# Experts: combination and gather between the two halves of the gate and up products; last updates in bank order, stored in four pieces

## The chip, the cores and the metric

The kernel runs on one core of a Trainium2 chip, as one launch. The metric is the device time in microseconds (us). A profile of one execution was taken beside it.

## The reference, cut to what matters

A token sequence of 256 tokens and 1024 features passes through a network of several blocks. The change touches only the last part, a mixture of 32 experts, of which each token takes two:

```python
# h (N,D): top-1 expert group, then top-2 experts inside it; no token dropping
def expert_block(args):
    xi, e = args
    return (jax.nn.silu(xi @ w_gate[e]) * (xi @ w_up[e])) @ w_down[e]   # 1024 -> 512 -> 1024
yb = lax.map(expert_block, (xb, block_expert)).reshape(n_blocks * MOE_BLOCK, d)
y = jax.ops.segment_sum(yb * slot_w[:, None].astype(yb.dtype), slot_tok, num_segments=n + 1)
...
x = x + gate_f * y.reshape(bsz, s, d)      # the last update, then the result
```

All is float32. In front of the experts lie a gated convolution block, dilated attention, two feed-forward blocks, a state-space branch, two attention-like branches and the routing; none of them is touched.

## The kernel before, in words

**Experts.** The kernel visits all 32 experts in order, one step each, written out (a second pass for experts with over 64 tokens exists behind a flag, `If(more == 1)`, and doesn't run here). An expert's weights are 6 MiB: gate and up (1024 x 512 each), and down (512 x 1024). Each expert has up to 64 slots. The step of expert e on TensorE (`moe_step`, from L1387):

1. gate and up: for each of eight blocks k of 128 features, four matmuls with 64 slots as the stationary operand (L1404, L1408), into one bank of `mixp`. After k = 3 the semaphore `half_used` is raised, after k = 7 the semaphore `C`. Ahead of k = 4 TensorE waits for the second half of the weights.
2. combination of expert e - 1 (`moe_combine`, L1374): 16 matmuls with 64 rows, in pairs, which add the expert's result, split in `e_y_hi` and `e_y_lo`, into the sums of all tokens. The sums stay in the four banks of `lin` for all experts; tile m of the output is half m % 2 of bank m // 2.
3. transposes: two of the hidden values `e_hid` (L1420) and two of the selection weights (L1422), which raise `D`.
4. gather (`moe_gather`, L1364): eight matmuls that pick two feature blocks of the tokens of an expert four to seven experts ahead (four experts, a quad, are gathered together, in four parts).
5. down: from the transposed hidden values (L1431), in two column halves, which raises `E`.

**The other engines in a step.** ScalarE takes Silu of the gate (L1853) after `C`, copies the gathered tokens out (`turned_tokens`, L1842), and rounds the down product into `e_y_hi` after `E` (L1858). VectorE multiplies Silu by up into `e_hid` (L2599), copies the transposed result (L2601, raises `dT`, for which down waits), makes the placement matrix and weight of the expert (L2602, L2603) and the selection weights of the next expert (L2570), and then the remainder `e_y_lo` (L2606, raises `yb`, for which the combination waits). Once per quad it makes the selection rows `e_sel` (L2562).

**Weights.** There are three sets of buffers, so expert e takes those of expert e - 3. SyncE issues all loads in order (`load_expert`, `load_third`): the first halves of gate and up after `half_used`, the second halves after `C`, down after `E`, each of expert e - 3.

**The end.** After the last expert `moe_last` adds its result to the sums and raises `y`. VectorE makes eight updates of x in order of m (L2617), and SyncE stores the result in two pieces of 512 KB (L659), each after four updates.

The order on each engine is written out by hand; no planner is at work.

Of the kernel before, what the change touches and what calls it, by code (L numbers as in the profile page):

```python
# [33 lines left out]
KD = D // P  # L34
# [18 lines left out]
QUAD = 4  # L53
# [129 lines left out]
def program(nc, A, out):  # L183
# [3 lines left out]
    with ctx:  # L187
# [7 lines left out]
        x = sb("x", [P, KD, T])  # L195
# [119 lines left out]
        stored = sem("stored")  # L315
        events = {}

        def ev(name):

            if name not in events:  # L320
                events[name] = sem(name)
            return events[name]
# [76 lines left out]
        def weight_slot(it, s):  # L399

            if isinstance(it, int):
# [13 lines left out]
        M = {n: sem(f"moe_{n}") for n in ("gu_loaded0", "gu_loaded1", "gu_loaded2", "d_loaded0", "d_loaded1", "d_loaded2", "sel", "selw", "hgT",  # L415
                                          "act_out", "hid", "dT", "yb", "A", "C", "D", "E", "y", "flag", "placed")}
# [69 lines left out]
        def statbank(n):  # L486

            return stat[:, 2 * (n % 2):2 * (n % 2) + 2, :].rearrange("p a t -> p (a t)")

        def mixbank(n):  # L490

            return mixp[:, 2 * (n % 2):2 * (n % 2) + 2, :].rearrange("p a t -> p (a t)")

        TURNS = ((0, 0), (1, 0), (0, 1), (1, 1))

        def turn_bank(n):
# [9 lines left out]
        def _(sp):  # L506
# [145 lines left out]
            with sp.If(more == 1):  # L652
                for p in range(1, PASSES):
                    with sp.Fori(0, E // 2) as it:
                        for s in range(2):
                            load_expert(ds(it * 2 + s, 1), s, it * 2 + (s - 1 + p * E))
            for half in range(2):
                sp.wait_ge(ev("x_out"), 4 * half + 4)
                sp.dma_start(out[:, 4 * half:4 * half + 4, :], x[:, 4 * half:4 * half + 4, :]).then_inc(stored, 16)  # L659
            sp.wait_ge(stored, 32)  # L660


        @block.tensor
        def _(pe):
# [693 lines left out]
            def moe_gather(quad, part, bank):  # L1358

                for j in range(2):  # L1360
                    k = slice((2 * part + j) * P, (2 * part + j + 1) * P)
                    for c in range(NT):
                        for n, t in enumerate((h_tm_hi, h_tm_lo)):
                            mm = pe.matmul(bank[:, j * T:(j + 1) * T], t[:, c, k], e_sel[:, quad % 2, c, :],  # L1364
                                           start=c == 0 and n == 0, stop=c == 1 and n == 1, skip_group_check=True)
                mm.then_inc(M["A"], 1)

            def moe_combine():

                for j in range(4):  # L1370
                    for part in (e_y_hi, e_y_lo):
                        for half in range(2):
                            m = half * 4 + j
                            mm = pe.matmul(lin[m // 2][:, (m % 2) * T:(m % 2 + 1) * T], part[64 * half:64 * half + 64, j * P:(j + 1) * P],  # L1374
                                           e_place[64 * half:64 * half + 64, :], start=False, stop=False, skip_group_check=True)
                return mm

            pe.wait_ge(M["sel"], 1)
            for part in range(4):
# [7 lines left out]
            def moe_step(it, s):  # L1387

                quad = s // QUAD
                slot, loads = weight_slot(it, s)  # L1390
                pe.wait_ge(M[f"gu_loaded{slot}"], loads * 32 + (16 * (EARLY - 2), 0, 32)[slot])
                first = isinstance(it, int) and it + s == 0
                if not first:
                    pe.wait_ge(M["hgT"], it * 8 + (4 * quad + 4))
                pe.wait_ge(M["hid"], it * 8 + (s + 1))
                for k in range(KD):
                    if first and k % 2 == 0:
                        pe.wait_ge(M["hgT"], k // 2 + 1)
                    if k == 4:
                        pe.wait_ge(panel_loaded[slot], PANEL_LOADS[slot] + (loads * 32 - 32, loads * 32, loads * 48 - 32)[slot])  # L1400
                    lhs = e_hgT[quad][:, k, s % QUAD * SLOTS:(s % QUAD + 1) * SLOTS]
                    for half in range(2):
                        o = mixbank(0)[64 * half:64 * half + 64, :]
                        pe.matmul(o[:, 0:T], lhs, gate_weights(slot, k)[:, half * T:(half + 1) * T], start=k == 0, stop=k == KD - 1,  # L1404
                                  skip_group_check=True)
                    for half in range(2):
                        o = mixbank(0)[64 * half:64 * half + 64, :]
                        mm = pe.matmul(o[:, T:2 * T], lhs, up_weights(slot, k)[:, half * T:(half + 1) * T], start=False,  # L1408
                                       stop=k == KD - 1, skip_group_check=True)
                    if k == 3:  # L1410
                        mm.then_inc(half_used, 1)
                mm.then_inc(M["C"], 1)
                if not isinstance(it, int) or it * 8 + s > 0:
                    pe.wait_ge(M["yb"], it * 8 + s)
                    pe.wait_ge(M["placed"], it * 16 + 2 * s)
                    moe_combine()
                pe.wait_ge(M["hid"], it * 8 + (s + 2))
                pe.wait_ge(M["selw"], it * 8 + (s + 1))
                for j in range(2):
                    pe.transpose(mixbank(1)[:, j * P:(j + 1) * P], e_hid[:, j * P:(j + 1) * P], K["ident"])  # L1420
                for c in range(NT):
                    mm = pe.transpose(mixbank(1)[:, T + c * P:T + (c + 1) * P], e_selw[:, s % 2, c, :], K["ident"])  # L1422
                mm.then_inc(M["D"], 1)
                pe.wait_ge(M["sel"], it * 2 + (quad + 2))
                pe.wait_ge(M["hgT"], it * 8 + (s + 4))
                moe_gather(quad + 1, s % QUAD, statbank(0))
                pe.wait_ge(M[f"d_loaded{slot}"], loads * (48 if slot == 2 else 16))
                pe.wait_ge(M["dT"], it * 8 + (s + 2))
                for k in range(4):
                    for half in range(2):  # L1430
                        mm = pe.matmul(statbank(1)[64 * half:64 * half + 64, :], e_hidT[:, k % 2, k // 2, :],  # L1431
                                       down_weights(slot, k, half), start=k == 0, stop=k == 3, skip_group_check=True)
                mm.then_inc(M["E"], 1)

            def moe_last(e):
                pe.wait_ge(M["yb"], e + 1)
                pe.wait_ge(M["placed"], 2 * e + 2)
                moe_combine().then_inc(M["y"], 1)

            for e in range(E):  # L1440
                moe_step(e // 8, e % 8)
# [442 lines left out]
        def _(dve):  # L1884
# [726 lines left out]
            with dve.If(more == 1):  # L2611
                with dve.Fori(E // 8, NE // 8) as it:
                    for s in range(8):
                        moe_step(it, s)
            dve.wait_ge(M["y"], 1)
            for m in range(KD):
                dve.scalar_tensor_tensor(x[:, m, :], lin[m // 2][:, (m % 2) * T:(m % 2 + 1) * T],  # L2617
                                         mod[:, 5 * KD + m:5 * KD + m + 1], x[:, m, :], ALU.mult, ALU.add)\
                    .then_inc(ev("x_out"), 1)
# [73 lines left out]
```

## Time and profile before

| | us |
|---|---|
| median of three runs | 1529.24 |
| lowest and highest run | 1523.67 and 1532.47 |
| the profiled execution's own time | 1524.76 |
| its span, first to last instruction | 1522.6 |

Over the span TensorE is busy for 1445.0 us (95%), VectorE 765.3 (50%), ScalarE 572.7 (38%) and GpSimd 286.1 (19%). The core read 373.35 MB of HBM, 246 GB/s over the span. Busy time is that of the instructions on an engine; matmuls are pipelined and their ends are modelled, so intervals between starts are safer than their durations. In rows of the timeline the first two numbers are start and duration in us; `x4` is a count of instructions of the form in the row; brackets hold the idle time of the engine before it and what ended it. `moe_low` and `moe_high` are two large memory areas that hold many of the experts' buffers, so the line number tells the operation. In the slices of the page each digit is a tenth of busy share in a fortieth of the span.

### The profile page before, as it was taken

The page shows a single profiled execution, that of the slowest core. Times are in us where ns is not written, and L with a number is a line of the kernel's source. Part 1 is how long each engine was busy: PE and PEld are TensorE (multiplying, and loading weights), DVE is VectorE, ACT ScalarE, POOL GpSimd, SP SyncE. Part 2 cuts the span into 40 slices and gives each one's busy share as a digit, 9 for nine tenths or more (in the row PEclk, how much of TensorE's full clock was granted, in tenths as well). Part 3 has the DMA queues.
Part 4 walks back from the last instruction along what each step waited for, and adds up shares of the span by engine and source line. Part 5 has one row for each costly group of instructions (what it writes and reads, how often), then busy time and mean ns, then how long its engine had stood idle before and what let it go on. Part 6 is the DMA issues. An engine that isn't in the chain of part 4 may idle for free.

```text
span 1522.6 us, 28468 instructions
## 1 busy us (share of the span) xinstructions
PE 1445.0 (95%) x11258; PEld 1208.2 (79%) x11258; DVE 765.3 (50%) x1406; ACT 572.7 (38%) x930; POOL 286.1 (19%) x118
## 2 busy tenths in 40 slices
PE   7988999999989999999999999998999999989896
PEld 5867999999948999998999888998566566555554
DVE  4954888648574888635463546644122222212122
ACT  3255555445354555437663126344111111111111
POOL 0001222212201122225863003772000000000000
PEclk9999999999999999999999999999999999999998
DMA  8684545664443555643543213668999999999995
GB/s 315 238 306 164 166 165 166 196 246 153 153 180 97 186 185 175 212 154 111 181 139 98 84 42 111 207 208 338 427 425 422 427 423 425 427 426 425 424 426 219
DMA packets 72097, 375.82 MB, mean 247 GB/s; under 512 B 8128, under 2 KB 8384, under 8 KB 49984
## 3 DMA queue, kind: packets, MB, share of 16 engines
q1 hardware_dynamic: 72000, 374.43, 65.3%
q8 instruction: 73, 1.20, 0.3%
q14 instruction: 24, 0.20, 0.0%
HBM read 373.35 MB, written 1.05 MB: 246 GB/s over the span
## 4 chain that ended last, share of the span: by engine, by line
PE 61%; issue 19%; SPq 7%; DMA 6%; DVE 5%; ACT 1%; POOL 1%; POOLq 0%; DVEq 0%; ACTq 0%
PE lin L692 9%; PE lin L693 8%; PE lin L694 8%; PE stat L1431 4%; PE mixp L1404 4%; PE mixp L1408 4%; DMA moe_low<-in_experts 4%; SPq L609 4%; PE lin L711 2%; PE stat L1364 2%; PE lin L1374 1%; DMA moe_high<-in_experts 1%; PE stat L692 1%; PE mixp L692 1%; PE mixp L693 1%
## 5 line engine op out<-in xcount | busy, mean ns | idle before, releaser
L692 PE MATMUL lin<-r_hi,w_hi 128*128 128x256 f32 x1464 | 425.4, 291 | 10.5 <-POOL w_lo L1875 5.1
L693 PE MATMUL lin<-r_lo,w_hi 128*128 128x256 f32 x1464 | 415.5, 284 | 0.0
L694 PE MATMUL lin<-r_hi,w_lo 128*128 128x256 f32 x1464 | 415.4, 284 | 0.0
L692 PEld LDWEIGHTS lin<-r_hi,w_hi 128*128 128x128 f32 x1464 | 282.0, 193 | 20.3 <-POOL w_lo L1875 6.7
L693 PEld LDWEIGHTS lin<-r_lo,w_hi 128*128 128x128 f32 x1464 | 282.3, 193 | 0.8
L694 PEld LDWEIGHTS lin<-r_hi,w_lo 128*128 128x128 f32 x1464 | 282.1, 193 | 0.0
L1875 POOL TENSOR_TENSOR w_lo<-ring,w_hi 128x1024 fp32r<-128x1024 f32 x43 | 110.7, 2575 | 560.4 <-ACT w_hi L1478 297.3
L1879 POOL TENSOR_TENSOR w_lo<-ring,w_hi 128x1024 fp32r<-128x1024 f32 x71 | 175.1, 2484 | 191.0 <-ACT w_hi L1472 190.9
L1908 DVE TENSOR_TENSOR w_lo<-ring,w_hi 128x1024 fp32r<-128x1024 f32 x129 | 161.6, 1257 | 85.8 <-ACT w_hi L1478 65.5
L1478 ACT ACTIVATE w_hi<-ring 128x1024 fp32r<-128x1024 f32 x124 | 129.7, 1049 | 57.3 <-PE mixp L694 49.1
L1472 ACT ACTIVATE w_hi<-ring 128x1024 fp32r<-128x1024 f32 x119 | 124.1, 1050 | 34.2 <-PE lin L694 16.7
L2599 DVE TENSOR_TENSOR moe_low<-moe_low,mixp 128x256 f32<-128x256 f32 x32 | 13.5, 422 | 207.7 <-ACT moe_low L1853 207.7
L1853 ACT ACTIVATE moe_low<-mixp 128x256 f32<-128x256 f32 x32 | 12.3, 385 | 221.9 <-PE mixp L1408 221.9
L711 PE MATMUL lin<-h,ring 128*128 128x256 f32 x400 | 89.5, 380 | 3.0 <-DVE h L1939 3.0
L711 PEld LDWEIGHTS lin<-h,ring 128*128 128x128 f32 x400 | 75.0, 190 | 16.4 <-issue 6.7
L2606 DVE SCALAR_TENSOR_TENSOR e_y_lo<-stat,moe_high,e_y_hi 128x512 fp32r<-128x512 f32 x32 | 24.0, 751 | 117.3 <-ACT e_y_hi L1858 117.3
L1431 PE MATMUL stat<-moe_high,moe_low 128*64 128x512 f32 x352 | 80.4, 598 | 0.0
L1560 ACT ACTIVATE sgf<-ub 128x256 f32<-128x256 f32 x44 | 18.4, 418 | 119.1 <-DVE ub L1990 119.1
L1404 PE MATMUL mixp<-moe_low,h 128*64 128x256 f32 x352 | 53.4, 382 | 6.6 <-DMA moe_low<-in_experts 4.0
L1404 PE MATMUL mixp<-moe_low,cat 128*64 128x256 f32 x352 | 53.4, 382 | 5.2 <-DMA moe_low<-in_experts 2.8
L1431 PEld LDWEIGHTS stat<-moe_high,moe_low 128*64 128x64 f32 x352 | 23.2, 136 | 40.7 <-issue 37.8
L1858 ACT ACTIVATE e_y_hi<-stat,moe_high 128x512 fp32r<-128x512 f32 x32 | 22.0, 687 | 88.1 <-PE stat L1431 88.1
(477 smaller groups left out, 2719.6 us busy)
## 6 DMA issues: line engine op xcount, KB each, us to landing
ring<-in_panels SPq DMA_DIRECT2D x272, 512.0 KB, 4.0
moe_low<-in_experts SPq DMA_DIRECT2D x64, 1024.0 KB, 22.8
moe_high<-in_experts SPq DMA_DIRECT2D x22, 2048.0 KB, 24.8
aring<-in_ada SPq DMA_DIRECT2D x24, 1024.0 KB, 6.0
ring<-in_experts SPq DMA_DIRECT2D x20, 1024.0 KB, 26.9
moe_high<-in_experts SPq DMA_DIRECT2D x20, 1024.0 KB, 22.0
cst<-in_experts SPq DMA_DIRECT2D x10, 1280.0 KB, 24.0
sq<-in_experts SPq DMA_DIRECT2D x10, 1024.0 KB, 29.5
```

Of the source, the lines that this page charges most:

```text
L609: sp.dma_start(dst[s][:, 4 * half:4 * half + 4, :].rearrange("p k f -> p (k f)"), A["experts"][e, part, :, half * 2048:(half + 1) * 2048]. ...
L692: pe.matmul(o, w_hi[:, slot, c], r[0], start=start, stop=False, skip_group_check=True)
L693: pe.matmul(o, w_hi[:, slot, c], r[1], start=False, stop=False, skip_group_check=True)
L694: return pe.matmul(o, w_lo[:, slot, c], r[0], start=False, stop=stop, skip_group_check=True)
L711: mm = pe.matmul(lin[b][:, 0:T], w[:, i, :], rhs[:, i, :], start=i == 0, stop=i == k - 1)
L1404: pe.matmul(o[:, 0:T], lhs, gate_weights(slot, k)[:, half * T:(half + 1) * T], start=k == 0, stop=k == KD - 1, skip_group_check=True)
L1431: mm = pe.matmul(statbank(1)[64 * half:64 * half + 64, :], e_hidT[:, k % 2, k // 2, :], down_weights(slot, k, half), start=k == 0, stop=k ...
L1472: act.activation(w_hi[:, n % RING, :], ring[:, n % RING, :], ACT.Copy).then_inc(w_hi_ready, 1)
L1478: act.activation(w_hi[:, n % RING, :], ring[:, n % RING, :], ACT.Copy).then_inc(w_hi_ready, 1)
L1875: pool.tensor_tensor(w_lo[:, POOL_SLOT, :], ring[:, POOL_SLOT, :], w_hi[:, POOL_SLOT, :].bitcast(F32), ALU.subtract).then_inc(w_split_pool, 1)
L1879: pool.tensor_tensor(w_lo[:, n % RING, :], ring[:, n % RING, :], w_hi[:, n % RING, :].bitcast(F32), ALU.subtract).then_inc(w_split_pool, 1)
L1908: dve.tensor_tensor(w_lo[:, n % RING, :], ring[:, n % RING, :], w_hi[:, n % RING, :].bitcast(F32), ALU.subtract)\
```

## The change

Combination and gather are moved from behind the gate and up products to between their two halves, ahead of the wait for the second half's weights. The last combination raises its semaphore twice, after each half of its matmuls; the eight updates are made in the order 0, 1, 4, 5, 2, 3, 6, 7, and the result is stored in four pieces of two tiles.

```diff
+        OUT_ORDER = (0, 1, 4, 5, 2, 3, 6, 7)
...
-            for half in range(2):
-                sp.wait_ge(ev("x_out"), 4 * half + 4)
-                sp.dma_start(out[:, 4 * half:4 * half + 4, :], x[:, 4 * half:4 * half + 4, :]).then_inc(stored, 16)
-            sp.wait_ge(stored, 32)
+            for n in range(0, KD, 2):
+                m = OUT_ORDER[n]
+                sp.wait_ge(ev("x_out"), n + 2)
+                sp.dma_start(out[:, m:m + 2, :], x[:, m:m + 2, :]).then_inc(stored, 16)
+            sp.wait_ge(stored, 64)
...
-            def moe_combine():
+            def moe_combine(done=None):
...
-                return mm
+                    if done is not None and j % 2 == 1:
+                        mm.then_inc(done, 1)
...
                     if k == 3:
                         mm.then_inc(half_used, 1)
+                        if not first:
+                            pe.wait_ge(M["yb"], it * 8 + s)
+                            pe.wait_ge(M["placed"], it * 16 + 2 * s)
+                            moe_combine()
+                        pe.wait_ge(M["sel"], it * 2 + (quad + 2))
+                        pe.wait_ge(M["hgT"], it * 8 + (s + 4))
+                        moe_gather(quad + 1, s % QUAD, statbank(0))
                 mm.then_inc(M["C"], 1)
-                if not isinstance(it, int) or it * 8 + s > 0:
-                    pe.wait_ge(M["yb"], it * 8 + s)
-                    pe.wait_ge(M["placed"], it * 16 + 2 * s)
-                    moe_combine()
...
-                pe.wait_ge(M["sel"], it * 2 + (quad + 2))
-                pe.wait_ge(M["hgT"], it * 8 + (s + 4))
-                moe_gather(quad + 1, s % QUAD, statbank(0))
...
-                moe_combine().then_inc(M["y"], 1)
+                moe_combine(M["y"])
...
-            dve.wait_ge(M["y"], 1)
-            for m in range(KD):
+            for n, m in enumerate(OUT_ORDER):
+                if n % 4 == 0:
+                    dve.wait_ge(M["y"], n // 4 + 1)
```

## Rows read from the trace of the kernel before

**Rows 1.** The page's slices of TensorE and of the DMA rate, whole span
```profile
PE   7988999999989999999999999998999999989896
...
GB/s 315 238 306 164 166 165 166 196 246 153 153 180 97 186 185 175 212 154 111 181 139 98 84 42 111 207 208 338 427 425 422 427 423 425 427 426 425 424 426 219
```
**Rows 2.** Windows: us, busy time (instructions) per engine, granted clock, DMA share, GB/s
```profile
1072.57:1302.69 230.12, 229.23 (x1866) 139.58 (x1868) 51.81 (x133) 33.74 (x71) 0.00 (x0) 1.00 1.01 425
1302.69:1504.20 201.51, 183.33 (x1470) 106.77 (x1468) 38.78 (x98) 25.55 (x54) 0.00 (x0) 1.00 1.00 420
1510.47:1519.00 8.53, 2.08 (x16) 1.96 (x16) 3.39 (x8) 0.69 (x1) 0.00 (x0) 0.62 0.03 9
```
**Rows 3.** TensorE's waits to 1302, then from it (total, times, longest); a load's landing
```profile
PE mixp L1420 <- DVE moe_low L2599: 0.9, 1, 0.9
...
PE mixp L1404 <- DMA moe_low<-in_experts: 6.8, 7, 1.3
...
moe_low<-in_experts SPq DMA_DIRECT2D x64, 1024.0 KB, 22.8
```
**Rows 4.** Timeline of ScalarE: Silu of experts 0, 17, 18 and 31
```profile
1072.57 0.38 ACT L1853 ACTIVATE moe_low<-mixp 128x256 f32<-128x256 f32 x1 [5.79 <-PE mixp L1408]
...
1296.42 0.39 ACT L1853 ACTIVATE moe_low<-mixp 128x256 f32<-128x256 f32 x1 [6.22 <-PE mixp L1408]
...
1309.89 0.38 ACT L1853 ACTIVATE moe_low<-mixp 128x256 f32<-128x256 f32 x1 [6.50 <-PE mixp L1408]
...
1504.20 0.38 ACT L1853 ACTIVATE moe_low<-mixp 128x256 f32<-128x256 f32 x1 [7.76 <-PE mixp L1408]
```
**Rows 5.** Timeline of TensorE, one step of the first stretch
```profile
1216.72 0.60 PE L1408 MATMUL mixp<-modrow,cat 128*64 128x256 f32 x4
1217.25 0.39 PE L1374 MATMUL lin<-e_place,e_y_hi 64*128 64x256 f32 x2
...
1218.19 0.28 PE L1374 MATMUL lin<-e_place,e_y_lo 64*128 64x256 f32 x2
1218.40 0.44 PE L1420 MATMUL mixp<-cst,moe_low 128*128 128x128 f32 x2
...
1218.82 0.36 PE L1364 MATMUL stat<-e_sel,h_tm_hi 128*128 128x256 f32 x1
...
1219.94 0.65 PE L1431 MATMUL stat<-cst,moe_low 128*64 128x512 f32 x2
...
1223.43 0.60 PE L1404 MATMUL mixp<-moe_low,h 128*64 128x256 f32 x4
```
**Rows 6.** Timeline of expert 0, which has no combination
```profile
1071.92 0.60 PE L1408 MATMUL mixp<-moe_high,cat 128*64 128x256 f32 x4
...
1072.99 0.42 DVE L2599 TENSOR_TENSOR moe_low<-moe_low,mixp 128x256 f32<-128x256 f32 x1 [7.58 <-ACT moe_low L1853]
1073.46 0.44 PE L1420 MATMUL mixp<-cst,moe_low 128*128 128x128 f32 x2 [0.94 <-DVE moe_low L2599]
...
1074.16 0.42 DVE L2601 COPY moe_low<-mixp 128x256 f32<-128x256 f32 x1 [0.75 <-PE mixp L1422]
```
**Rows 7.** Timeline of VectorE, after that step's down product
```profile
1224.36 0.75 DVE L2606 SCALAR_TENSOR_TENSOR e_y_lo<-stat,moe_high,e_y_hi 128x512 fp32r<-128x512 f32 x1 [3.66 <-ACT e_y_hi L1858]
```
**Rows 8.** Timeline of TensorE, half 1 of the last expert
```profile
1500.47 0.65 PE L1404 MATMUL mixp<-moe_low,h 128*64 128x256 f32 x4 [1.33 <-DMA moe_low<-in_experts]
```
**Rows 9.** Timeline of the end, and the stores' landing
```profile
1514.24 0.58 PE L1374 MATMUL lin<-e_place,e_y_hi 64*128 64x256 f32 x2 [3.82 <-issue]
...
1515.70 0.62 PE L1374 MATMUL lin<-e_place,e_y_lo 64*128 64x256 f32 x2
1516.36 3.23 DVE L2617 SCALAR_TENSOR_TENSOR x<-lin,mod,x 128x256 f32<-128x256 f32 x8 [4.42 <-PE lin L1374]
1518.05 1.91 SPq L659 DMA_DIRECT2D out_x<-x  x2
...
out_x<-x SPq DMA_DIRECT2D x2, 512.0 KB, 2.6
```

## The prediction

> **What bounds the kernel now.** I read the page's slices first, then the windows of the expert stage, the waits, and the timeline of one step. The slices show TensorE at nine tenths nearly everywhere and, in the last third, a DMA rate that stands at about 425 GB/s [rows 1]. Two resources are near full there, so the question is which one ends each expert. The windows separate two stretches: in 1072.57 to 1302.69 us TensorE is busy for 229.23 of 230.12 us, in 1302.69 to 1504.20 us for 183.33 of 201.51 us, with DMA at 425 and 420 GB/s [rows 2]. The waits agree: before 1302 us TensorE waited once (for VectorE, in the first expert) and for no weights; after it, it waits for transfers [rows 3]. So TensorE enters the experts behind the transfers, runs at its own pace and catches up; only then do transfers pace it.
>
> The Silu rows of ScalarE give both paces [rows 4]. Expert 0 has its Silu at 1072.57, expert 17 at 1296.42: 223.85 / 17 = 13.17 us a step, TensorE's pace (called P). The next step, to 1309.89, is the first longer one. Expert 31 has its Silu at 1504.20: 207.78 / 14 = 14.84 us, the pace of the transfers; an expert is 6 MiB (6.29 MB), and 6.29 MB at 425 GB/s is 14.80 us. The lead that TensorE has to make up is 17 x (14.84 - 13.17) = 28 us. A load takes 22.8 us from issue to landing [rows 3], so the queue holds over 20 us of work, and a buffer given back a few us later starves nothing.
>
> The mean step is (1504.20 - 1072.57) / 31 = 13.92 us. This is the number that decides: all 32 experts end at the time of the transfers as long as P stays under about 13.9 us. If P rises above it, TensorE does not catch up by expert 31 and each tenth of a us of P costs 3.1 us.
>
> **The change: the step in TensorE's order.** Now, a step is: gate and up (16 groups of four matmuls), combination, transposes, gather, down. The reading of one step [rows 5]: the last gate/up group is issued at 1216.72, combination at 1217.25 to 1218.19 (its last pair), transposes at 1218.40, gather at 1218.82, down at 1219.94, the next expert's first gate group at 1223.43. So 3.22 us pass from the last gate/up group to down, down takes 3.49, and 15 intervals of 0.431 us between 16 groups are 6.47: 13.18 together, which is P.
>
> Those 3.22 us also hold two chains of other engines. The Silu and the multiply turn the gate/up result into what is transposed; while they run, the combination keeps TensorE busy. Then VectorE copies the transposed result, and the gather keeps TensorE busy. The change takes both covers away, since combination and gather stand in the middle of gate/up, and nothing else is queued on TensorE between the last gate/up group and the transposes, or between the transposes and down.
>
> What the first chain costs bare is in the trace, since expert 0 has no combination: last group 1071.92, Silu 1072.57, multiply 1072.99, transposes 1073.46 [rows 4, 6]: 1.54 us from group to transposes, where the covered step has 1.68, all but 0.53 of it filled. The second chain is nowhere bare. Its parts are: from transposes to the copy 0.70 us (1073.46 to 1074.16), the copy 0.42, and the step from VectorE to TensorE, which in the first chain was 1073.46 - 1073.41 = 0.05 us [rows 6]. That gives 1.17; I take 1.19. It can't be under 1.12 (copy's start and length), and from 1.40 on it would need a release five times that of the first chain.
>
> What the insertion costs in the middle: from the last group before it to the first after it 0.43 us pass now. New: 0.53 from group to combination, 0.94 to its last pair, 0.21 from there to the next operation, and for the gather 1219.94 - 1218.82 = 1.12 to the next operation [rows 5]. Together 2.80. The low bound is 2.42 (0.53, and eight pairs and eight matmuls at 0.118, 0.94 / 8, with no time for a change of shape), the high one 3.0 (a further 0.2 for the added switch back into an open product).
>
> The new step: down 3.49, seven intervals of half 0 3.02, insertion 2.80, seven of half 1 3.02, bare chain one 1.54, bare chain two 1.19: **P' = 15.06 us**. With both low bounds (2.42 and 1.12) it is 14.61; with the high ones (3.0 and 1.40) 15.47. All three are above 13.9, and the taken one is above the transfers' 14.84 too: TensorE never catches up, waits for no weights, and paces all 32 experts.
>
> **The waits that move.** The combination now waits for VectorE's e_y_lo of the expert before. That ends at 1224.36 + 0.75 = 1225.11 [rows 7], 1.68 us after the half's first group at 1223.43; the combination comes 3.5 us after it. No wait. If ScalarE and VectorE took 1.8 us longer there, it would begin to cost. The gather waits for selection rows made a quad ahead, and for ScalarE to have emptied its bank one step before: free. ScalarE's copy of the gathered tokens now stands behind the Silu, and is wanted a whole down product later. SyncE's three waits per expert are for half 0 used (unchanged place), C (now 2.4 us later against the half) and E; behind 22.8 us of queue they cost nothing, and with P' above the transfers' pace the queue only thins, by 32 x 0.22 = 7 us.
>
> **Where transfers paced it.** In the last expert TensorE sat idle for 1.33 us ahead of half 1 for weights [rows 8]; the insertion would have filled such gaps. This is the whole gain that the order can bring, and it is one of waits that aren't there any more once P' exceeds 14.84.
>
> **The end.** After the last down product the chain is ScalarE's and VectorE's rounding, then the last combination, 1514.24 on, at a granted clock of 0.62 in that window, so in part at the 1.2 GHz level [rows 2, 9]. Its eight groups are (1515.70 - 1514.24) / 7 = 0.21 us apart, and the updates start at 1516.36. With a signal after half of it the first four updates start 4 x 0.21 = 0.84 us earlier. They take 0.40 us each (3.23 for eight), so the four others find their sums ready: the updates end 0.84 earlier. The first four updates read banks 0 and 2 of the sums, while the second half of the combination writes banks 1 and 3. The last store is 256 KB rather than 512 KB: 262 kB less at 425 GB/s is 0.6 us. Its issue and its wait to landing stay; the four issues (two take 1.91 us in all, begun before the last updates) lie beside updates that come 0.8 us a pair. I take 1.4 us off, between 0 (if the extra issues eat it) and 2.
>
> **The sum**, against the profiled execution (span 1522.6, time 1524.76). First expert: only the gather is inserted, 1.3 us. Then 31 steps: 31 x (15.06 - 13.92) = 35.3. From the last Silu to down: 2.57 now (3.22 less the 0.65 from group to Silu, 1072.57 - 1071.92), 2.08 then (1.54 + 1.19 - 0.65): 0.5 off. End: 1.4 off. Total +34.7: 1559.5. The medians shown stand 4.5 us above the profiled execution and scatter by 9 us; part of that scatter should be the transfers' pace, which no longer sets the end, so I add 1 and not 4.5: **1560.5 us**. Low bound: P' = 14.61 gives 1524.8 + 1.3 + 21.4 - 0.5 - 2 = 1545. High: P' = 15.47 gives 1524.8 + 1.3 + 48.1 - 0.5 + 0 = 1573.7, and 1578 on the median's level.
>
> **Rivals.**
> *The transfers go on setting the end.* If the two chains weren't bare (the engines' hand-overs overlap more than rows 6 show) so that P' stays under 13.9, all experts end as now, and only the end's 1.4 us are won, with up to 0.5 for the last step: 1523 us on the profiled level, 1527 on the median's. For it speaks that DMA is at 425 GB/s from 1072 us on; against it, that P' would have to shed 1.2 us with no work left on TensorE to hide the chains, and that expert 0 shows TensorE idle for 0.94 us before its transposes though the gather was still to come. Chance 0.06.
> *Faster.* The gaps ahead of half 1 close and buffers turn over sooner, if the transfers of the later stretch are in truth held by releases and not by bandwidth. Up to 14 x (14.84 - 13.17) = 23 us are there to win: 1501 to 1515. It decides the case only if the rate can rise above 425 GB/s when releases come earlier; the same 425 and 420 in both stretches [rows 2] speak against it, and C is released later, not earlier. Chance 0.03.
> *The clock falls.* Each step gets two new idle gaps of about 1 us or less. The rows: with gaps of up to 1.33 us the window 1302.69 to 1504.20 has a granted clock of 1.00, and the window at the end, with 3.8 us of idle before its first matmul, reads 0.62 [rows 2, 8, 9]. If the down product came at 1.2 GHz behind the gap in each step, twice 3.49, P' would be 18.5 and the time about 1667. Chance 0.02. Beside that row, the Trainium skill ("TensorE: Matmul & The Clock Gate", the part on a second failure mode, cycling through PSUM) says that brief idles between groups of matmuls, often enough repeated, can make the gate oscillate; this is the rule that speaks against the change. By the row the sum holds, by the rule it would be the time just named.
>
> **How the numbers follow.** TensorE sets the pace as summed: 0.89. The range 1546 to 1574 takes in its bounds but for the thin ends; the rivals lie outside. A difference of 0.5% (7.6 us) is about what can be told from no change. Faster 0.04 (the second rival, and 0.01 of the first), same 0.06, slower 0.90 (this case and the clock's, rounded).
>
> **What would show it.** Right: Silus 15.0 to 15.1 us apart from the second expert to the last; transposes 1.54 us after the last gate/up group, waiting for VectorE's multiply, and down 1.19 us after the transposes, waiting for VectorE's copy; no wait of gate/up for weights; DMA in the expert stage below 425 GB/s (about 417); first update less than 1.5 us after the last combination's first matmul. Wrong: a step of 14.8 with waits for weights, a combination that waits for e_y_lo, or a step under 13.9.

## The result

The changed kernel takes 1565.03 us (median of four runs, 1563.56 to 1570.06) against 1528.47 us of the kernel before (four runs, one more than stood above); the ratio is 1.0256, with an interval of 1.0227 to 1.0286. It is slower by 2.6%. The forecast was 1560.5 us and "slower", with a range of 1546 to 1574. The profiled execution has a time of 1565.05 us and a span of 1562.9, 40.3 us more than the span before.

First the Silu rows of ScalarE, which answer to [rows 4]: experts 0, 1 and 31.

```profile
1074.42 0.38 ACT L1856 ACTIVATE moe_low<-mixp 128x256 f32<-128x256 f32 x1 [7.09 <-PE mixp L1411]
...
1089.63 0.38 ACT L1856 ACTIVATE moe_low<-mixp 128x256 f32<-128x256 f32 x1 [8.67 <-PE mixp L1411]
...
1545.85 0.38 ACT L1856 ACTIVATE moe_low<-mixp 128x256 f32<-128x256 f32 x1 [8.67 <-PE mixp L1411]
```

31 steps take 471.43 us, 15.21 each, where they took 431.63 us (13.92) before, with one pace from the first step to the last: 39.8 of the 40.3 us. The rest is 0.56 us by which the experts begin later in this execution (first gate group at 1065.95 instead of 1065.39), 1.29 in expert 0, and 1.35 won between the last Silu and the end (17.05 instead of 18.40).

Now one step in TensorE's timeline, which answers to [rows 5] and [rows 6]: transposes and down of one expert, then half 0, combination, gather, half 1 and transposes of the next.

```profile
1227.39 0.44 PE L1426 MATMUL mixp<-cst,moe_low 128*128 128x128 f32 x2 [0.94 <-DVE moe_low L2602]
...
1228.65 3.65 PE L1434 MATMUL stat<-moe_high,moe_low 128*64 128x512 f32 x16 [0.61 <-DVE moe_low L2604]
...
1232.11 0.63 PE L1407 MATMUL mixp<-ring,cat 128*64 128x256 f32 x4
...
1235.13 0.63 PE L1411 MATMUL mixp<-sq,cat 128*64 128x256 f32 x4
...
1235.69 0.39 PE L1376 MATMUL lin<-e_place,e_y_hi 64*128 64x256 f32 x2
...
1236.83 0.39 PE L1366 MATMUL stat<-e_sel,h_tm_hi 128*128 128x256 f32 x1
...
1237.98 0.65 PE L1407 MATMUL mixp<-ring,cat 128*64 128x256 f32 x4
...
1241.05 0.60 PE L1411 MATMUL mixp<-modrow,cat 128*64 128x256 f32 x4
...
1242.59 0.44 PE L1426 MATMUL mixp<-cst,moe_low 128*128 128x128 f32 x2 [0.94 <-DVE moe_low L2602]
```

The reader sees two idle times that [rows 5] don't have, each put down to VectorE: 0.94 us ahead of the transposes (for the product of Silu and up) and 0.61 ahead of down (for the copy of the transposed values). The first is the idle time of expert 0 in [rows 3, 6], now in every step. TensorE's waits, the window from first to last Silu and one of its first half, and a load's landing, which answer to [rows 2, 3]:

```profile
PE mixp L1426 <- DVE moe_low L2602: 30.1, 32, 0.9
PE stat L1434 <- DVE moe_low L2604: 19.5, 32, 0.6
...
1074.42:1545.85 471.43, 423.45 (x3348) 268.59 (x3348) 90.52 (x231) 55.88 (x125) 0.00 (x0) 1.00 0.94 386
...
1074.42:1302.69 228.27, 204.90 (x1620) 129.99 (x1620) 43.54 (x111) 27.20 (x61) 0.00 (x0) 1.00 1.01 413
...
moe_low<-in_experts SPq DMA_DIRECT2D x59, 1024.0 KB, 8.7
```

32 waits of each kind, and none for weights. While loads run, DMA falls from 425 to 413 GB/s, which is one expert's 6.29 MB in each step of 15.21 us, and loads land 8.7 us after their issue, not 22.8: the queue thins since TensorE gives buffers back more slowly than memory could fill them. The 386 is a mean over a window whose end has no load in it: the last one is issued at 1506.07 us, 40 us ahead of the last Silu. The DMA share (the number ahead of the rate) reads 1.01 in that first half with either kernel, so it does not tell who sets the pace; the two kernels with lighter loads below do.

### The profile page after: what moved, and what is told of

It is laid out like the page before. It is cut to its first block, busy times and chain, and to the rows that moved or that the text cites. A ratio compares the mean times of both kernels' runs of the same rounds, so it can differ in the third digit from the quotient of the medians.

```text
span 1562.9 us, 28470 instructions
## 1 busy us (share of the span) xinstructions
PE 1458.8 (93%) x11258; PEld 1232.4 (79%) x11258; DVE 764.6 (49%) x1406; ACT 569.4 (36%) x930; POOL 285.9 (18%) x118
## 3 DMA queue, kind: packets, MB, share of 16 engines
HBM read 373.35 MB, written 1.05 MB: 240 GB/s over the span
## 4 chain that ended last, share of the span: by engine, by line
PE 72%; issue 19%; DVE 6%; ACT 2%; POOL 0%; DMA 0%; POOLq 0%; DVEq 0%; ACTq 0%
PE lin L694 8%; PE lin L695 8%; PE lin L696 8%; PE stat L1434 7%; PE mixp L1407 7%; PE mixp L1411 7%; PE stat L1366 3%; PE lin L1376 2%; PE lin L713 2%; PE stat L694 1%; PE mixp L694 1%; PE mixp L695 1%; PE stat L696 1%; PE stat L695 1%; PE mixp L696 1%
## 5 line engine op out<-in xcount | busy, mean ns | idle before, releaser
L1434 PEld LDWEIGHTS stat<-moe_high,moe_low 128*64 128x64 f32 x352 | 27.7, 136 | 51.9 <-issue 51.9
```

## The experiments

All kernels but before, light_before and tail_wide have the end as changed, and differ from the changed kernel in the place of combination and gather or in what is named. The numbers to compare are the time of the 31 steps from first to last Silu and that from the last Silu to the end of the span; what lies ahead of the first Silu differs by up to 6 us from one profiled execution to the next (1071.94 in early_branch, 1077.64 in comb_only, with the same code up to there), so that times alone would blur a difference of a few us. The kernel before was run again beside each group of experiments, with medians of 1529.33, 1526.58 and 1526.25 us; the ratios are to these, and the medians of different groups are not to be compared.

| kernel | 31 steps, us | per step | last Silu to end | median, us | ratio to before (interval) |
|---|---|---|---|---|---|
| before | 431.63 | 13.92 | 18.40 | 1528.47 | 1 |
| changed | 471.43 | 15.21 | 17.05 | 1565.03 | 1.0256 (1.0227 to 1.0286) |
| comb_only | 444.54 | 14.34 | 17.32 | 1540.96 | 1.0072 (1.0048 to 1.0096) |
| gather_only | 440.05 | 14.20 | 17.53 | 1535.88 | 1.0053 (1.0032 to 1.0073) |
| both_ahead | 486.70 | 15.70 | 14.32 | 1577.27 | 1.0318 (1.0280 to 1.0356) |
| tail_only | 431.77 | 13.93 | 16.87 | 1527.99 | 0.9986 (0.9968 to 1.0004) |
| light_before | 408.31 | 13.17 | 18.28 | 1503.05 | 0.9838 (0.9815 to 0.9860) |
| light_after | 471.42 | 15.21 | 16.97 | 1568.29 | 1.0271 (1.0248 to 1.0295) |
| tail_wide | 431.67 | 13.92 | 17.41 | 1525.30 | 1.0000 (0.9983 to 1.0018) |
| early_branch | 441.35 | 14.24 | 14.71 | 1530.65 | 1.0025 (1.0012 to 1.0039) |
| late_full | 435.83 | 14.06 | 16.99 | 1529.37 | 1.0018 (1.0006 to 1.0030) |
| late_comb | 431.51 | 13.92 | 17.70 | 1526.63 | 1.0000 (0.9987 to 1.0014) |
| last_first | 431.74 | 13.93 | 16.91 | 1525.32 | 0.9984 (0.9971 to 0.9996) |

### Half the move: comb_only and gather_only

The theory says that each of the moved pieces had hidden one chain of other engines: the combination that of ScalarE's Silu and VectorE's product, the gather that of VectorE's copy. The rival says that the price is that an open product is broken.

comb_only puts the gather back behind the transposes:

```diff
                             moe_combine()
-                        pe.wait_ge(M["sel"], it * 2 + (quad + 2))
-                        pe.wait_ge(M["hgT"], it * 8 + (s + 4))
-                        moe_gather(quad + 1, s % QUAD, statbank(0))
...
                 mm.then_inc(M["D"], 1)
+                pe.wait_ge(M["sel"], it * 2 + (quad + 2))
+                pe.wait_ge(M["hgT"], it * 8 + (s + 4))
+                moe_gather(quad + 1, s % QUAD, statbank(0))
```

> The changed kernel with the gather back behind the transposes: only the combination stands between the halves. Theory of bare chains: the Silu and multiply chain is bare (1.55 us from the last gate/up group to the transposes), the copy of the transposed values is covered by the gather (1.54 us from transposes to down, as before). Step = down 3.46 + half 0 3.02 + insertion of the combination 0.56 + 0.93 + 0.21 + half 1 3.07 + 1.55 + 1.54 = 14.34 us; TensorE gains 0.5 us a step on the transfers and doesn't catch up; time about 1537 us, 12 above before. Rival (the price lies in breaking open the gate/up product, not in the chains): as long as one break stands, the whole 2 us a step stay, 15.2 us and about 1563 us.

gather_only puts the combination back behind the gate and up products:

```diff
                         mm.then_inc(half_used, 1)
-                        if not first:
-                            pe.wait_ge(M["yb"], it * 8 + s)
-                            pe.wait_ge(M["placed"], it * 16 + 2 * s)
-                            moe_combine()
...
                 mm.then_inc(M["C"], 1)
+                if not first:
+                    pe.wait_ge(M["yb"], it * 8 + s)
+                    pe.wait_ge(M["placed"], it * 16 + 2 * s)
+                    moe_combine()
```

> The changed kernel with the combination back behind the gate/up products: only the gather stands between the halves. Theory of bare chains: Silu and multiply are covered (1.68 us from last group to transposes), the copy is bare (1.26 us from transposes to down). Step = 3.46 + 3.02 + 1.70 + 3.07 + 1.68 + 1.26 = 14.19 us; time about 1533 us. Rival (the break itself): 15.2 us a step and about 1563 us.

Measured: 14.34 and 14.20 us a step, as the theory has it (14.34 and 14.19) and about a us under the rival. The timeline of TensorE in comb_only shows the first wait kept and the second gone:

```profile
1234.74 0.60 PE L1411 MATMUL mixp<-modrow,cat 128*64 128x256 f32 x4
1236.28 0.44 PE L1423 MATMUL mixp<-cst,moe_low 128*128 128x128 f32 x2 [0.94 <-DVE moe_low L2602]
...
1237.61 0.28 PE L1366 MATMUL stat<-e_sel,h_tm_lo 128*128 128x256 f32 x1
1237.82 2.36 PE L1434 MATMUL stat<-cst,moe_low 128*64 128x512 f32 x9
```

and in gather_only the first gone and the second kept:

```profile
1231.18 0.28 PE L1376 MATMUL lin<-e_place,e_y_lo 64*128 64x256 f32 x2
1231.39 0.44 PE L1426 MATMUL mixp<-cst,moe_low 128*128 128x128 f32 x2
...
1232.66 2.33 PE L1434 MATMUL stat<-cst,moe_low 128*64 128x512 f32 x9 [0.61 <-DVE moe_low L2604]
```

The median of comb_only is 4 us over what was written for it and that of gather_only 3; in the profiled execution of comb_only the first Silu, ahead of every difference, already stands at 1077.64, 5 us late. The steps themselves are off by none.

### No broken product: both_ahead

Gather and combination stand ahead of half 0, so that gate and up run through unbroken:

```diff
+                pe.wait_ge(M["sel"], it * 2 + (quad + 2))
+                pe.wait_ge(M["hgT"], it * 8 + (s + 4))
+                moe_gather(quad + 1, s % QUAD, statbank(0))
+                if not first:
+                    pe.wait_ge(M["yb"], it * 8 + s)
+                    pe.wait_ge(M["placed"], it * 16 + 2 * s)
+                    moe_combine()
                 for k in range(KD):
...
-                            moe_combine()
...
-                        moe_gather(quad + 1, s % QUAD, statbank(0))
```

> The changed kernel with gather and combination (in this order) moved from between the halves to ahead of the first half, so that no open product is broken. Theory of bare chains: both chains stay bare, and the combination now meets the wait for e_y_lo, which ends 1.70 us after the place where half 0 starts now, while the gather ahead of it fills 1.2 us: about 0.5 us more. Step 15.7 us, time about 1579 us. Rival (the break itself is the price): step 13.2 to 13.7 us, and no more than 1530 us. It also tests how near the moved wait is: with 0.5 us of it here, its room between the halves is the 3 us of half 0 less that.

15.70 us a step, as forecast: both chains stay bare, and the third wait comes to them. TensorE's waits in the expert stage:

```profile
PE mixp L1426 <- DVE moe_low L2602: 30.1, 32, 0.9
PE stat L1434 <- DVE moe_low L2604: 19.5, 32, 0.6
PE lin L1376 <- DVE e_y_lo L2609: 14.7, 32, 1.6
```

The first two are to the digit those of the changed kernel. So the break is not what costs; taking the covers away is. Without the third wait (14.7 us over 32 experts, 0.46 each) the unbroken step would be 15.24 us, against 15.21 broken. The way back from gather or combination into gate and up makes the first interval 0.48 us instead of 0.43 (1237.98 to 1238.46 in the changed kernel), and both_ahead has that too, ahead of half 0 (1239.91 to 1240.39). The time came out 2 us under the expectation, for the gap ahead of the last combination was missing (last part of the experiments).

### Who sets the pace: light_before and light_after

One MiB less of down weights is loaded per expert, in the kernel before and in the changed one:

```diff
-                sp.dma_start(e_wd[s].rearrange("p k f -> p (k f)"),
-                             A["experts"][e, 2, :, :].rearrange("e p f -> p (e f)")).then_inc(M[f"d_loaded{s}"], 16)
+                sp.dma_start(e_wd[s][:, 0:2, :].rearrange("p k f -> p (k f)"),
+                             A["experts"][e, 2, :, 0:2048].rearrange("e p f -> p (e f)")).then_inc(M[f"d_loaded{s}"], 16)
...
-                sp.dma_start(cst[:, spare:spare + 2560], down[:, 0:2560]).then_inc(M["d_loaded2"], 16)
+                sp.dma_start(cst[:, spare:spare + 512], down[:, 0:512]).then_inc(M["d_loaded2"], 16)
```

> The kernel before with one MiB less of down weights loaded per expert from expert 3 on (the down product runs on what was in the buffer, so the output is not the reference's); all instructions of TensorE, VectorE and ScalarE are the same. An expert's loads then take 5.24 MB / 425 GB/s = 12.3 us, less than TensorE's 13.18. If transfers set the late steps of the kernel before, its waits for weights go and all 31 steps are 13.18 us: last Silu about 23 us earlier, time about 1502 us. If TensorE set them: no change.

> The same lighter loads in the changed kernel. Theory (TensorE's own pace of 15.21 us sets all steps, transfers none): nothing moves, about 1563 to 1565 us. Rival (transfers still share in the pace of the changed kernel, by releases that come later or by load on memory): it falls by several us, up to 20.

With lighter loads the kernel before gains 23.3 us in its steps (431.63 to 408.31), all at TensorE's 13.17; the changed kernel gains 0.01 us. Its last Silu, and ahead of it that of the kernel before with light loads:

```profile
1484.02 0.38 ACT L1853 ACTIVATE moe_low<-mixp 128x256 f32<-128x256 f32 x1 [6.22 <-PE mixp L1408]
```

```profile
1545.23 0.38 ACT L1856 ACTIVATE moe_low<-mixp 128x256 f32<-128x256 f32 x1 [8.67 <-PE mixp L1411]
```

The idle time of ScalarE in brackets is 6.22 us in the first, the value of TensorE's pace in [rows 4], where the kernel before has 7.76 in that place. This settles both halves of the argument: transfers set the late steps before, and no step after.

### Where transfers set the pace: late_full and late_comb

From expert 20 on, where TensorE has caught up, late_full has the order of the changed kernel, late_comb only its combination; all earlier steps have the old order:

```diff
+                late = isinstance(it, int) and it * 8 + s >= 20
...
                         mm.then_inc(half_used, 1)
...
+                        if late:
+                            if True:
+                                pe.wait_ge(M["yb"], it * 8 + s)
+                                pe.wait_ge(M["placed"], it * 16 + 2 * s)
+                                moe_combine()
...

```

> The end as changed; combination and gather stand between the halves only from expert 20 on, where TensorE has caught up with the transfers, and in the old places before. Theory (the pace decides: 15.21 us a step against the transfers' 14.84): in expert 20 the insertion of 2.85 us stands in a gap of about 1.3 us, its Silu comes 0.9 us later, and each further step adds 15.21 - 14.84 = 0.37 us as soon as the wait ahead of the first half is used up: last Silu 4.5 to 5 us later, 0.4 back at its down product, so 4 to 4.5 us above the end alone, about 1528 us. Rival (the change's cost is in the early steps only, and where TensorE waits for transfers it is free or a gain): as the end alone or under it, 1523.8 us or less. No wait for weights from expert 21 or 22 on, by the theory.

> As late_full, but only the combination stands between the halves from expert 20 on; the gather stays behind the transposes. A step of TensorE is then 14.34 us, under the transfers' 14.84, and the 1.70 us of insertion fit the time between the end of half 0 and the landing of half 1's weights (1.9 us). Theory: the transfers set the pace on, nothing is lost, and the last down product starts 0.1 us sooner after its Silu: the end alone within 0.3 us, 1523.7 us. Rival (a bare chain costs its idle time wherever it stands): 12 steps of 1.15 us, 14 us more.

late_full: 435.83 us of steps, 4.1 more than tail_only; late_comb: 431.51, 0.3 less. In late_comb 12 steps for which TensorE alone needs 14.34 us cost nothing, though each has the idle time of 0.94 us; in late_full 12 steps at 15.21 cost 4.1 us. TensorE's waits from 1302 us on, late_full first:

```profile
PE mixp L1432 <- DVE moe_low L2612: 11.3, 12, 0.9
PE stat L1444 <- DVE moe_low L2614: 7.3, 12, 0.6
...
PE mixp L1408 <- DMA moe_low<-in_experts: 1.6, 2, 1.2
PE mixp L1408 <- DMA sq<-in_experts: 0.2, 1, 0.2
```

```profile
PE mixp L1429 <- DVE moe_low L2608: 11.3, 12, 0.9
...
PE mixp L1408 <- DMA moe_low<-in_experts: 2.0, 4, 1.2
PE mixp L1408 <- DMA modrow<-in_experts: 1.0, 4, 0.3
```

In late_comb the wait for VectorE replaces wait for weights; in late_full three small waits for weights are left, two in expert 19, ahead of the change of order, and 0.2 us ahead of expert 20; from expert 22 on all its steps are 15.2 us, and TensorE sets the pace. (late_comb's profiled time, 1526.42 us, is 2.7 over its expectation, though its steps are not: its first Silu comes 2.5 us later than in the kernel before, ahead of every difference.) An idle time costs only what brings the step above the transfers' 14.84. The order that was to fill the gaps for weights does that, and wins nothing, since the weights land when they land.

### The end: tail_only and tail_wide

tail_only is the old order of the step with the changed end. tail_wide has updates in the order of the tiles and the two stores of before:

```diff
-            for n, m in enumerate(OUT_ORDER):
-                if n % 4 == 0:
-                    dve.wait_ge(M["y"], n // 4 + 1)
+            for m in range(KD):
+                if m in (0, 2):
+                    dve.wait_ge(M["y"], m // 2 + 1)
```

> The kernel before in its expert steps, with only the change at the end (two signals of the last combination, updates in bank order, four stores). First update 0.86 us earlier after the last combination's start than before (1.26 instead of 2.12 us), last update to the end of the span 2.9 us: together 0.9 to 1.0 us off, 1523.8 us against the profiled 1524.8, too little for a verdict by time; the rows decide. Rival: the four issues cost what the signal gains, 0 off.

> The end alone again, but with updates in the order 0 to 7 (the second signal waited for ahead of tile 2) and the two stores of 512 KB of the kernel before. First update 1.26 us after the last combination's start; whether the smaller last store is worth its 0.6 us: if it is, the last update to the end of the span is 0.6 us longer here than with four stores; if smaller rows move slower and eat it, as the changed kernel's 2.9 against 3.0 suggests, the two are equal within 0.1.

The end of the changed kernel, which answers to [rows 9]:

```profile
1555.52 0.58 PE L1376 MATMUL lin<-e_place,e_y_hi 64*128 64x256 f32 x2 [3.86 <-issue]
...
1556.78 3.22 DVE L2621 SCALAR_TENSOR_TENSOR x<-lin,mod,x 128x256 f32<-128x256 f32 x8 [3.61 <-PE lin L1376]
...
out_x<-x SPq DMA_DIRECT2D x4, 256.0 KB, 2.5
```

The updates start 1.26 us after the combination instead of 2.12: the second signal is worth 0.86 us, in tail_wide too (1514.42 to 1515.68). From the last update to the end pass 2.9 us with four stores (changed, tail_only) and 3.0 with two (before, tail_wide): the smaller last store is worth 0.1 us, not 0.6. In the last microseconds four stores (tail_only) move at some 270 to 400 GB/s, two (tail_wide) at some 390 to 416; the packet counts are 576 and 288 for the same 1.05 MB. The lower rate is a small part of the answer: by an estimate from these rates 524 kB at 410 GB/s take 1.3 us and 262 kB at 330 take 0.8, which still is 0.5 us less. DMA stands at 0 GB/s between the two stores and never between the four, which fits a last store that still finds the one before it in the queue; no run separates this. tail_only's ratio of 0.9986 (0.9968 to 1.0004) doesn't tell it from before, as expected; its updates started 0.78 us after the combination and not 1.26, since the combination's groups came 0.12 us apart in this execution, at a granted clock of 1.00 (2.4 GHz), where the kernel before has 0.21 us and 0.50 (1.2 GHz). The idle time ahead of them was 3.75 us, nearly the 3.82 of the kernel before; in late_full it is 4.29 us, with 0.12 us and 1.00 again. So the length of that idle time alone does not settle the clock behind it; what does stays open.

### The gap ahead of the last combination: early_branch and last_first

In the kernel before 2.3 us pass between e_y_lo and the last combination. Behind expert 31 TensorE takes a branch on the second pass. early_branch takes it ahead of expert 30:

```diff
-            for e in range(E):
+            for e in range(E - 2):
                 moe_step(e // 8, e % 8)
...
             with pe.Else():
+                for e in range(E - 2, E):
+                    moe_step(e // 8, e % 8)
                 moe_last(E - 1)
```

> The end alone, plus TensorE's branch on the second pass moved from behind expert 31 to ahead of expert 30 (both arms then hold experts 30 and 31). The 2.3 us that TensorE spends between e_y_lo and the last combination are, by the theory that they belong to the branch, spent in the gaps ahead of expert 30 where it waits for transfers; then the last combination starts about 0.1 us after e_y_lo, and after 1.5 us of idle instead of 3.8 its clock may hold (0.12 instead of 0.21 us a group, 0.7 us more). Against the kernel before: 0.9 + 2.2 + 0.4 to 0.7, about 1521 us. Rival: the 2.3 us belong to the idle engine's start and not to the branch; then as the end alone, 1523.8 us.

The gap at the end goes (14.71 us from last Silu to the end, 2.2 less than tail_only), but a gap four times as large stands where the branch now is, so that the kernel is slower by 0.25% instead of the expected 4 us faster. TensorE's first gate group of expert 30, and the window of that idle time with the packets of the instruction queue in it:

```profile
1490.00 1.12 PE L1407 MATMUL mixp<-moe_low,h 128*64 128x256 f32 x4 [9.36 <-issue]
...
1480.70:1490.00 9.30, 0.00 (x1) 0.14 (x2) 0.75 (x1) 0.68 (x1) 0.00 (x0) 0.77 1.00 420
1490.00:1496.40 6.40, 6.40 (x33) 5.13 (x34) 0.00 (x0) 0.00 (x0) 0.00 (x0) 0.53 1.02 429
...
q8 instruction: 2, 0.03, 1.3%
```

9.4 us idle while DMA moves weights at 420 GB/s, then 6.4 us at a granted clock of 0.53, the 1.2 GHz level, with groups 0.86 us apart instead of 0.43. So the gap goes with the branch, and it is longer where DMA is full. That the branch waits there for its own instructions, behind the queued weights, fits, but no run separates this. The Trainium skill ("Runtime: NRT & Kernel Launch", "Instruction fetch mechanics") says that a taken branch whose target isn't in the engine's present window of pages forces a fetch by DMA before execution goes on; this trace agrees as far as it goes, with two packets of instructions (0.03 MB) in the 9.3 us, where the 80 us before show one in about 20.

last_first leaves the branch where it was and does the last combination ahead of it:

```diff
                 moe_step(e // 8, e % 8)
+            moe_last(E - 1)
             pe.wait_ge(M["flag"], 1)
...
-            with pe.Else():
-                moe_last(E - 1)
```

> The order of the steps as before and the end as changed, but the last combination of the first pass stands ahead of TensorE's branch on the second pass (whose steps then combine their own expert). If the 2.3 us between e_y_lo and the last combination belong to the branch, they go, and with 1.5 us of idle instead of 3.8 the groups stay 0.12 us apart as they did in both_ahead (there 1568.40 to 1568.46, updates 0.78 after it): 0.9 + 2.3 + 0.4 = 3.6 us under the kernel before, 1521.2 us on the profiled level. Rival: they belong to the idle engine or to where its instructions lie, and stay: 1523.8 us.

The combination starts 0.05 us after e_y_lo and at a granted clock of 1.00; its first matmul and the updates:

```profile
1516.68 0.39 PE L1376 MATMUL lin<-e_place,e_y_hi 64*128 64x256 f32 x2 [1.57 <-DVE e_y_lo L2611]
...
1517.47 3.23 DVE L2624 SCALAR_TENSOR_TENSOR x<-lin,mod,x 128x256 f32<-128x256 f32 x8 [0.84 <-PE lin L1376]
```

But in the profiled execution 5.1 us pass from the last update to the end instead of 2.9, so that all is given back (16.91 against 16.87). Two things in its trace differ from the changed kernel's: from 1519.95 to 1520.5 us, amid the stores, DMA moves only 11 to 32 GB/s (never under 180 there in the changed kernel), and the last data move at 1523.3, 2.5 us ahead of the end of the span (1.0 in the changed kernel). The median of twelve runs is 1525.32 us, against 1526.25, with a ratio of 0.9984 (0.9971 to 0.9996): by the ratio 2.4 us are won, by the medians 0.9, and 3.6 were expected. The end alone has 0.9986, so that no gain of this order over it is shown. Whether the branch that now runs during the stores delays the end was not tried. both_ahead has no gap at all, with the branch in the old place (1568.40 to 1568.46), so that something else in the code decides as well; where its instructions come to lie would fit, but was not tried.

## Why the prediction was right, and its misses

*What decides: P against 13.9.* The mechanism held as written. light_before and light_after tell who paces; late_comb shows that an idle time under the transfers' pace is free, late_full that above it each step adds its excess.

*The price of the step.* 15.06 forecast, 15.21 measured (range of the bounds 14.61 to 15.47, but outside the 15.0 to 15.1 named as the sign of being right). By terms: down 3.49, measured 3.46 (1228.65 to 1232.11); half 0 3.02 and 3.02; insertion 2.80 and 2.85; half 1 3.02 and 3.07; first chain 1.54 and 1.54; second chain 1.19 and 1.26. The second chain was the mis-sized one, by 0.07 us: its release took about 0.15 us and not the 0.05 to 0.07 of the first, as the copy starts 0.69 after the transposes and ends at 1.11. With 0.05 more in each of insertion and half 1, and 0.03 less for down, this makes the 0.15, and 31 steps make 4.5 us of it.

*Both covers.* Shown by halves: comb_only loses one (14.34), gather_only the other (14.20); 0.42 and 0.27 over the old mean of 13.92, though 1.29 together in the changed kernel. The parts of TensorE's own pace add up (1.17 + 1.02 = 2.19 over 13.17, against 2.04; the 0.15 too much is that each half alone leaves gate and up and comes back to it once: 1.68 and 1.70 us from group to group, against 2.85 and 0.43), but the first 0.75 us of it is hidden by transfers in the mean.

*Waits that move.* No wait for e_y_lo in the changed kernel, as forecast: it ends 1.88 us ahead of the combination (1233.81 and 1235.69). both_ahead puts the combination ahead of it and meets the wait.

*SyncE's queue.* The direction was right, the size not. Loads land 8.7 us after issue, while a thinning by 7 us from 22.8 was forecast. The 417 GB/s held while loads ran (413, for a step of 15.21 instead of 15.06), but not for the expert stage as a whole, at 386: 386 GB/s over 471.43 us are 182 MB, which is 29 experts' weights. So the weights of about three experts, as many as there are sets of buffers, were there at the first Silu, and the sum counted 31.

*The end.* 1.9 us forecast, 1.35 measured. The step that failed is the store: "262 kB less at 425 GB/s is 0.6 us" was 0.1. It priced the last store by its size and at the rate of the loads alone; where the other 0.5 us went is open but for the 0.1 of the lower rate. The signal (0.84 and 0.86) and the last down product (0.5 and 0.41) held.

*The level.* 1 us was added for the scatter of the medians. The profiled changed execution (1565.05) lies on its median, so nothing should have been added. On the profiled level the forecast was 1559.5, and 5.6 us are missing: 4.5 in the steps, 0.55 at the end and 0.56 that this execution lost ahead of the experts. That the forecast time of 1560.5 is off by only 4.5 is luck, as the 1 us covers most of the last two. On the medians the change costs 36.6 us, on the profiled executions 40.3, since the profiled one of before lies 3.7 under its median.

*The rivals.* The first fell with the two idle times in every step and a pace of 15.21 us, well above 13.9, that lighter loads leave as it is (light_after). The second (faster) fell: late_full puts the moved work into the gaps for weights and is slower by 0.18%, and light_before shows that it is the amount loaded that set the late steps. The third, the clock, fell too: 62 idle times of 0.94 and 0.61 us in 471 us, and a granted clock of 1.00 in that window. The rule of the Trainium skill ("TensorE: Matmul & The Clock Gate", on a second failure mode) that brief idles repeated between groups of matmuls can make the gate oscillate could have shown here, for these idle times are such brief ones; this trace does not show it, and the 1667 us that the prediction worked out for a fallen clock did not come.

## What to carry to other kernels

Ahead of moving work into an engine's gap, ask what that work hides where it stands: an independent piece behind a product is often the cover of another engine's chain, and its price when bare can be read off the one step that lacks it. Take both paces from the trace, that of the engine and that of the transfers, and how far the engine is behind; a gap for weights isn't free time while the weights themselves set the end. And judge such a move by the slowest pace over the whole loop, not by the steps in which the gaps are.

## What the runs showed of the hardware that was not expected

A branch that TensorE takes while DMA is full of weights left it idle for 9.36 us and then at 1.2 GHz for 6.4 us; the same branch behind the last load goes with a gap of 2.1 to 2.8 us between e_y_lo and the last combination, and in one kernel with none. Four stores of 256 KB (576 packets for 1.05 MB) moved at some 270 to 400 GB/s where two of 512 KB (288 packets) moved at some 390 to 416; whether the size of the packets or that of the stores decides was not separated. After idle times of 3.75 and 4.29 us TensorE's next groups ran at a granted clock of 1.00 (tail_only, late_full), after 3.82 us at 0.50 (before).
